# Decoder step on eight cores: weights and x of the odd layer's input projection begun in the stage ahead, sample padding left out, cache rows stored from the staging buffers, state stores moved

## The edit

Weight chunks 0 and 1 of `oi` and its first two tiles of x are loaded during `eo`, into the buffers of `even_w_out` and of the gates (`early`); for that GpSimd waits in `eo` until the output weights are split. In `oi` the thin product no longer waits for the split of the weights, GpSimd begins its split of chunk 1 after that of chunk 0, and of x only one tile is split ahead of the weights. The sample's time mixing leaves out its second chunk and three levels. The state stores are issued ahead of the last rows' store. The cache rows are stored from the staging buffers in `oi`, and the copies in window attention are gone.

```diff
 # project_in (oi)
-        wc = ctx.enter_context(nc.sbuf_tensor(f"{ph}_w", [P, RAW, KD, CW], FP32))
+        wc = early["w"] if early else ctx.enter_context(nc.sbuf_tensor(f"{ph}_w", [P, RAW, KD, CW], FP32))
...
-            for c in range(RAW):
+            for c in range(0 if early is None else RAW, RAW):
                 load(c)
...
+                    if early:
+                        pool.wait_ge(s["w_split"], c)
                     raw, high, low = wc[:, c % RAW, :, 0:cw], w_high[:, b, :, 0:cw], w_low[:, b, :, 0:cw]
...
-                pe.wait_ge(s["w_split"], c + 1)
+                if lo is None:
+                    pe.wait_ge(s[f"w_loaded{b}"], 16 * sum(len(w) for w, _ in chunks[b:c + 1:SLOTS]))
+                else:
+                    pe.wait_ge(s["w_split"], c + 1)
...
-            for t in split_order[0:4]:
-                split(t)
...
+            for t in split_order[0:1]:
+                split(t)
             split_w()
-            for t in split_order[4:]:
+            for t in split_order[1:]:
                 split(t)
...
-            for i, t in enumerate(split_order):
-                if i >= SLOTS:
-                    sp.wait_ge(s["x_split"], i - SLOTS + 1)
+            for i, t in enumerate(split_order[SLOTS:], SLOTS):
+                sp.wait_ge(s["x_split"], i - SLOTS + 1)
                 sp.dma_start(x_in[:, i % SLOTS, :, 0:x_rows(t)], ...)
 # time_mix (em)
+SAMPLE_LEVELS = 2
+        normed = lambda t: HP if t == NPT else UNITS
+        levels = lambda t: SAMPLE_LEVELS if t == NPT else L
+        def works(t, g):
+            return g == 0 or t < NPT
...
             for t in range(STEPS):
+                if t - 2 == NPT:
+                    store_state(NPT - 1, state_p_out, 0)
+                    store_state(NPT, state_s_out, 3)
                 if has(t - 2):
                     store(t - 2)
...
-            for t, (dst, slot) in ((NPT - 1, (state_p_out, 0)), (NPT, (state_s_out, 3))):
-                ...
...
             def level(t, lv):
+                if lv > levels(t):
+                    return
                 for g in range(2):
+                    if not works(t, g):
+                        continue
 # project_gated (eo)
+            sp.wait_ge(s["gated"], NT)
+            next_x(sp)
             store(NT - 1)
...
             gate(0)
+            pool.wait_ge(s["w_split"], KW)
             pool.wait_ge(s["old"], 16 * 3)
...
+                if t == 5:
+                    next_weights(pool)
 # window_attention
             for b in range(NB):
                 load(b)
-
-                if b == NB // 2:
-                    beside(sp)
 # odd_tiles
-        tiles = [(t * P, P, [(0, P, p1[t * P:(t + 1) * P, cols])]) for t in range(first, last)]
+        tiles = [(t * P, P, [(0, P, p1[t * P:(t + 1) * P, cols])] + kept_rows(t)) for t in range(first, last)]
...
+                if kv is not None:
+                    outs.append((row, NS, o[f"kv{w}_sample"][w - DT:, kv, part]))
 # decoder_step
-        def new_keys(eng):
-            for g, w in enumerate(WINDOWS):
-                for kv in range(2):
-                    ...
-                    eng.dma_start(o[f"kv{w}"][0:n, kv], p1[N_S - n:N_S, cols]).then_inc(kv_stored, 16)
+                def load_odd_w(eng):
+                    for c in range(SLOTS):
+                        eng.dma_start(odd_w[:, c], odd_chunks[c][0][0]...).then_inc(odd_in[f"w_loaded{c}"], 16)
+                def load_x1(eng):
+                    for i, t in enumerate(x_order[0:SLOTS]):
+                        eng.wait_ge(even_out[f"xT_stored{t % SLOTS}"], 16 * (t // SLOTS + 1))
+                        eng.dma_start(x1_in[:, i, ...], x1T[t, ...]).then_inc(odd_in[f"x_loaded{i}"], 16)
```

More of the change, by code:

```diff
@@ L97, in _, with project_in @@
                         sp.sem_clear(sem)
-def project_in(nc, ph, x_high, x_low, chunks, kept, x_source=None, ident=None, pad_rows=(), few=None, beside=(), mix=None, x_tiles=None):
+def project_in(nc, ph, x_high, x_low, chunks, kept, x_source=None, ident=None, pad_rows=(), few=None, beside=(), mix=None, x_tiles=None, early=None):
     NB, BESIDE = 6, 6
@@ L137, in project_in @@
         stage = ctx.enter_context(nc.sbuf_tensor(f"{ph}_stage", [P, NB, CW], FP32))
-        if x_source is not None or x_tiles is not None:
+        if early:
+            x_in = early["x"]
+        elif x_source is not None:
             x_in = ctx.enter_context(nc.sbuf_tensor(f"{ph}_x_in", [P, SLOTS, KD, P], FP32))
@@ L143, in project_in @@
         s = Sems(nc, ctx, ph, "one ident_zero ident w_high w0_high w0_low w_split tile_done even_out odd_out "
-                              "mu0 mu1 mix_in mix_out tap_in u_made tanh gate_mid gate_out x_high x_split x_loaded0 x_loaded1 " + " ".join(f"stored{i}" for i in range(NB)), kept)
+                              "mu0 mu1 mix_in mix_out tap_in u_made tanh gate_mid gate_out x_high x_split " + " ".join(f"stored{i}" for i in range(NB)), kept)
         block = ctx.enter_context(nc.Block())
-        first_x = [tile[0] // P for tile in chunks[0][1] if tile[0] is not None] if x_tiles is not None else []
-        split_order = first_x + [t for t in range(X_TILES) if t not in first_x] if x_tiles is not None else []
+        split_order = early["order"] if early else []
         def split_tile(t):
@@ L424 @@
 LEVELS = 6
+SAMPLE_LEVELS = 2
+assert DT == 2 ** (SAMPLE_LEVELS + 1)
 LD_SCALE = -0.6065306597126334
@@ L576, in has @@
             return 0 <= t < NT
+        normed = lambda t: HP if t == NPT else UNITS
+        levels = lambda t: SAMPLE_LEVELS if t == NPT else L
+        def works(t, g):
+            return g == 0 or t < NPT
         def level_count(t, lv, g):
-            return 2 * (L * t + lv - 1) + g + 1
+            return 2 * L * t + (lv if t == NPT else 2 * (lv - 1) + g + 1)
         def tx_count(t, lv, g):
-            return 2 * (LEVELS * t + lv) + g + 1
+            return 2 * LEVELS * t + (lv + 1 if t == NPT else 2 * lv + g + 1)
+        all_tx = lambda t: tx_count(t, levels(t), 0 if t == NPT else 1)
+        all_masked = lambda t: 4 * t + (2 if t == NPT else 4)
         turn_bank = {"b": PREP, "z": S_BANK, "k": S_BANK + 1, "r": U_BANK}
@@ L652, in _, with store_state @@
             sp.dma_start(p_sp[0:1, 0:SHIFT_W].rearrange("o (p n) -> (o p) n", n=P), first[0:FIRST_ROWS, 0, :]).then_inc(s["first_out"], 16)
+            def store_state(t, dst, slot):
+                sp.wait_ge(s["s_new"], index[t, 0 if t == NPT else 1] + 2)
+                for here, there in sides(slot, dst):
+                    sp.dma_start(there, here).then_inc(s["state_out"], 16)
             for t in range(STEPS):
+                if t - 2 == NPT:
+                    store_state(NPT - 1, state_p_out, 0)
+                    store_state(NPT, state_s_out, 3)
                 if has(t - 2):
@@ L663, in _ @@
                     next_rows(sp)
-            for t, (dst, slot) in ((NPT - 1, (state_p_out, 0)), (NPT, (state_s_out, 3))):
-                sp.wait_ge(s["s_new"], index[t, 0 if t == NPT else 1] + 2)
-                for here, there in sides(slot, dst):
-                    sp.dma_start(there, here).then_inc(s["state_out"], 16)
             for b in range(SLOTS):
@@ L720, in finish_a @@
             def finish_a(t):
+                n = normed(t)
                 pool.wait_ge(s["var"], t + 1)
-                g.tensor_tensor(rstd[:], var[:], half[:], ALU.pow).then_inc(s["rstd"], 1)
+                g.tensor_tensor(rstd[:, 0:n], var[:, 0:n], half[:, 0:n], ALU.pow).then_inc(s["rstd"], 1)
             def finish(t):
-                b = t % SLOTS
+                b, n = t % SLOTS, normed(t)
+                chunks_ = n // HP
+                yb, out = y[:, b, 0:HD * n], yout[:, b, 0:HD * n]
+                chunked = lambda ap: ap.rearrange("p (c n) -> p c n", c=chunks_)
+                of_units = lambda ap: ap.rearrange("p c (q d) -> p c q d", q=HP)
                 pool.wait_ge(s["ynorm"], t + 1)
                 pool.wait_ge(s["bonus"], t + 1)
-                g.tensor_tensor(by_chunk(y[:, b, :]), by_chunk(y[:, b, :]), param(GB), ALU.add)
+                g.tensor_tensor(chunked(yb), chunked(yb), each(par[:, GB, :], chunks_), ALU.add)
                 if t >= SLOTS:
                     pool.wait_ge(s[f"stored{b}"], 32 * (t // SLOTS))
[L732 to L735, removed]
+                share = chunked(bonus[:, t % BONUS_RING, 0:n]).unsqueeze(3).broadcast_to([P, chunks_, HP, HD])
+                do(g.tensor_tensor(of_units(chunked(out)), of_units(v_of(t)[:, 0:chunks_]), share, ALU.mult))
+                g.tensor_tensor(out, yb, out, ALU.add).then_inc(s["gated"], 1)
             shift(0)
@@ L817, in norm_a @@
             def norm_a(t):
-                yu = by_unit(y[:, t % SLOTS, :])
+                n = normed(t)
+                yu = y[:, t % SLOTS, 0:HD * n].rearrange("p (u d) -> p u d", d=HD)
                 dve.wait_ge(s["y_out"], index[t, 0 if t == NPT else 1] + 1)
```

(84 more changed lines are left out.)

15 lines of the change are left out of this document (6 added, 9 removed).

## The program it belongs to

```python
# layer 0 (even): RWKV-7 time mixing beside a short gated conv
p = x @ w_in
yA, shift_new, s_new = rwkv7_mix(pA, shift_prev, s0, *rw)     # a scan over the rows; the state s_new is an output
yB, conv_new = short_conv_mix(pB, conv_prev, conv_w)
x = layer_norm(ALPHA * x + concat([yA * silu(zA), yB * silu(zB)]) @ w_out)

# layer 1 (odd): dilated window attention, 3 groups of 8 heads x 64
p = x @ w_in                                                  # 1024 -> 5120 columns: q, k, v of 3 groups, gate
for g, (window, dilation) in enumerate(((128, 1), (512, 4), (2048, 16))):
    o, lse = dilated_window_attn(q[g], k[g], v[g], window, dilation)
    new_buf = stack([kcat, vcat])[-window:]                   # the K/V cache rows are an output
x = layer_norm(ALPHA * x + (merged o * silu(z)) @ w_out)
```

## The kernel as it stood

| | before |
|---|---|
| median of 3 runs | 2166.48 us (2161.76 to 2227.22) |
| profiled execution, its own time | 2168.76 us |
| its span, slowest of the 8 cores (core 1) | 2167.0 us |
| spans of the 8 cores | 2139.5 to 2167.0 us |
| busy: PE / DVE / POOL / ACT | 1785.2 / 903.6 / 682.8 / 405.5 us |
| input projection of layer 1, three products, PE | 140.6 + 140.1 + 139.7 us |
| its weight loads `oi_w<-in_odd_w_in` | 10 of 2048 KB, 10.0 us to landing (median) |
| its stores `s_p<-oi_stage` | 42 of 256 KB, 2.0 us to landing (median) |

### Its profile

One profiled execution on the slowest core, in us unless ns is written; L12 is line 12 of the kernel. 1 busy time (PEld: TensorE's weight loads), 2 busy tenths in 40 slices (PEclk: granted clock), 3 DMA queues, 4 the chain that ended last, 5 costly groups with the idle time before them and its releaser, 6 DMA issues. The chain is left out here.

```text
span 2167.0 us, 50601 instructions; the slowest of 8 cores (2139.5 to 2167.0 us)
## 1 busy us (share of the span) xinstructions
PE 1785.2 (82%) x22237; PEld 1572.6 (73%) x22237; DVE 903.6 (42%) x1845; ACT 405.5 (19%) x903; POOL 682.8 (32%) x385
## 2 busy tenths in 40 slices
PE   3899999999999669998989999299469999674344
PEld 3899999999999648877778788188357777563221
DVE  3422235334212156777777776555350000142133
ACT  1100000000111023433334333111120000042110
POOL 3022222101322042444434443554136466000101
PEclk9899999999999869999999999599789999896577
DMA  7744444333211272234343300355342333447512
GB/s 174 185 149 134 146 126 120 88 96 96 85 54 43 60 145 35 41 76 132 61 118 55 72 18 9 94 204 172 126 158 79 122 115 120 122 91 198 153 46 75
DMA packets 143637, 227.27 MB, mean 105 GB/s; under 512 B 24776, under 2 KB 92806, under 8 KB 143050
## 3 DMA queue, kind: packets, MB, share of 16 engines
q1 hardware_dynamic: 121590, 147.59, 24.0%
q0 software_dynamic: 17568, 56.01, 10.3%
q10 hardware_dynamic: 4260, 20.43, 3.1%
HBM read 156.82 MB, written 85.58 MB: 112 GB/s over the span
## 5 line engine op out<-in xcount | busy, mean ns | idle before, releaser
L228 PE MATMUL ei_ps<-ei_w_high,x_high 128*128 128x336 f32 (+4 forms) x1616 | 495.1, 306 | 39.6 <-DVEq L296 30.3
L228 PE MATMUL ei_ps<-ei_w_high,x_low 128*128 128x336 f32 (+4 forms) x1616 | 495.4, 307 | 0.0
L228 PE MATMUL ei_ps<-ei_w_low,x_high 128*128 128x336 f32 (+4 forms) x1616 | 494.9, 306 | 0.0
L228 PEld LDWEIGHTS ei_ps<-ei_w_high,x_high 128*128 128x128 f32 (+2 forms) x1616 | 297.8, 184 | 42.6 <-DVEq L296 30.3
L228 PEld LDWEIGHTS ei_ps<-ei_w_low,x_high 128*128 128x128 f32 (+2 forms) x1616 | 298.1, 184 | 1.8
L228 PEld LDWEIGHTS ei_ps<-ei_w_high,x_low 128*128 128x128 f32 (+2 forms) x1616 | 297.2, 184 | 1.8
L190 POOL TENSOR_TENSOR ei_w_high<-ei_w,ei_one 128x2688 fp32r<-128x2688 f32 (+1 forms) x13 | 54.2, 4169 | 504.3 <-PE ei_ps L228 495.2
L228 PE MATMUL oi_ps<-oi_w_high,x_high 128*128 128x512 f32 (+1 forms) x352 | 140.6, 399 | 6.0 <-POOL oi_w_low L193 6.0
L228 PE MATMUL oi_ps<-oi_w_high,x_low 128*128 128x512 f32 (+1 forms) x352 | 140.1, 398 | 0.0
L228 PE MATMUL oi_ps<-oi_w_low,x_high 128*128 128x512 f32 (+1 forms) x352 | 139.7, 397 | 0.0
L311 DVE TENSOR_TENSOR ei_stage<-ei_ps,ei_mu 128x336 f32<-128x336 f32 (+5 forms) x85 | 42.7, 502 | 178.7 <-PE ei_ps L228 144.2
(11 more groups left out here) (273 smaller groups left out, 3249.1 us busy)
## 6 DMA issues: line engine op xcount, KB each, us to landing
oi_w<-in_odd_w_in POOLq DMA_DIRECT2D x10, 2048.0 KB, 10.0
em_rkv<-s_p SPq DMA_DIRECT2D x32, 384.0 KB, 5.5
em_rkv<-s_p_before POOLq DMA_DIRECT2D x32, 384.0 KB, 6.5
s_p<-oi_stage SPq DMA_DIRECT2D x42, 256.0 KB, 2.0
s_p<-ei_stage SPq DMA_DIRECT2D x60, 168.0 KB
s_p_before<-ei_stage SPq DMA_DIRECT2D x60, 168.0 KB
ei_x_in<-in_xT SPq DMA_DIRECT2D x15, 512.0 KB, 6.4
out_kv_sample<-in_cache ACTq DMA_DIRECT2D x15, 512.0 KB
```

What stands on the lines that cost most here:

```text
L228: mm = nc.tensor.matmul(ps[n % NB][0:rows, 0:cw], x[:, k, lo:lo + rows], y[:, b, k, 0:cw], start=(k == 0 and i == 0), stop=(k == KD - 1 an ...
```

## On the chip

The edit saved 3.3% of the run time.

The changed kernel took 2096.65 us (median of 4 runs, 2094.11 to 2099.37) against 2170.48 us for the kernel before (4 runs). In some executions the cores of one die are granted a lower clock and the time is some per cent longer, so ratios and comparisons leave such runs out, here the one of 2227.22 us of the kernel before. The ratio is 0.9673, with a 95% interval of 0.9633 to 0.9713: 71 us less. The profiled execution took 2094.98 us; its slowest core was core 6, with a span of 2093.2 us, and the eight cores spanned 2077.0 to 2093.2 us.

A forecast was written before the change was run, and what follows sets the result against it. TensorE runs 82% of the span; the change acts on three stretches where it stands still. Gains of 16, 28 and 32 us, 4 us back: 2166.5 - 76 + 4 = 2094 us, range 2078 to 2114.

The forecast's parts named there:

- Window attention: In window attention, the 34.2 us wait on wa_k goes with the 5.5 MB of copies ahead of its loads: 32 us off.
- Time mixing: At the end of time mixing, fewer sample levels, half the normalisation and earlier state stores together take 16 us off.
- The three levels left out: In the sample tile, three levels (13.7 us) go, partly interleaved with the last prompt tile's recurrence: 8 us counted.
- The halved normalisation: At the end of time mixing, the sample's normalisation works on half the columns: about 3 us off its chain.
- the earlier state stores: At the end of time mixing, eight state stores move ahead of the last row store: 5 us off.
- Between the layers: With weights and x already there, full tiles begin some 8 us after the stage, at about 1562 instead of 1591: 28 us.
- The price: 4 MB of weights share DMA engines with the gated stage's loads, some 40 more stores leave the staging ring: 4 us back.
- The way to a slower kernel: Added stores hold the staging ring: 42 stores, each awaited 2.1 us, give back 88 us, about 2178 us; slower chance 0.01.

## Review

### Why the prediction was right in its time and wrong in one step

The time was forecast as 2094 us and measured as 2096.65 us. The main cause of the outcome is idle time of TensorE that was taken away in three places. The largest is window attention, which fell by 37.5 us: TensorE had stood still there for 34.8 us (median of the eight cores), waiting for loads behind 5.5 MB of copies. The end of time mixing gave 18.7 us and the passage between the layers 15.4. Two terms came out larger than forecast and one much smaller, so it is in part luck that the total came within 3 us.

- **Window attention, forecast 32 us, measured 37.5.** The forecast said that 5.5 MB of copies from DRAM to DRAM, issued among the block loads, fill the DMA engines and that TensorE's 34 us wait on `wa_k` goes with them. It did: idle time inside the stage fell by 33.4 us. TensorE's busy time fell by 3.9 us more, as its granted clock had been 0.50 in the ten microseconds in which that stop ended. With this change alone (cache rows stored from the staging buffers, no copies), window attention fell from 126.8 to 89.8 us and the kernel by 34 us (ratio 0.9844). With the copies kept and only issued after the loads, window attention fell as far, but the wait for sample attention grew from 14.2 to 38.7 us and the kernel gained 12 us. So the gain needs the copies away from both sets of loads. Their bytes are still moved (227.27 MB by DMA before and with this change alone), but during the input projection: the copied rows were already in its staging buffers, and storing them from there a second time cost that stage nothing (282.1 us against 282.0), where the DMA engines were busy 33% of the time before and 39% with the added stores. Copies from DRAM to DRAM issued there were not tried.
- **Time mixing, forecast 16 us, measured 18.7.** The three levels left out and the second chunk gave 12.5 us where 8 were counted. The stage's length scatters: its median over the cores was 587.2 to 590.5 us in the four kernels with the old mixing and 577.3 to 580.1 in the four with the new, so the saving is about 10 us. That the forecast took too much as hidden behind the last prompt tile is likely but not shown, as no run separates levels and chunk. The halved normalisation and the earlier state stores gave 6.2 us of the 8 counted: the last rows' store now waits for the state stores, from 1356.9 to 1359.2 us, which gives back 2.3 of the 5 us counted for them. With the changes of time mixing alone both differences were there again (10.9 and 6.2 us), but the kernel's time fell only by 9 to 14 us.
- **Between the layers, forecast 28 us, measured 15.4.** This is the step that failed: the forecast counted the whole earlier start of the full tiles as a gain and put the waits inside the stage at nothing. The start was right: full tiles began 7.5 us after the stage did, where 8 were forecast, and 27.6 us sooner after the stage ahead, where 28 were forecast (the forecast's own two times, 1562 and 1591 us, are 29 apart). But from there to its end the stage took 12.1 us longer. VectorE and ScalarE split all eleven tiles of x before they copy the first result, and the stage has six PSUM banks, which TensorE fills in 30.7 us. Before, five tiles were split when the full tiles began, and the last split ended 26.4 us later, in time. The change splits one tile ahead of the weights instead of four, so that one was split, and the last split ended 43.2 us later. TensorE stood still for 12.2 us on the slowest core, and for 12.0 to 13.6 us on the eight. (Counted from the stage's first matmul, the same sum is 31.7 us less ahead of the stage and 16.3 us more in it; 3.9 us of both are the small product of the sample rows, which now starts before the weights are split.) With the early weights and x alone the wait was 12.3 to 15.5 us and the kernel gained only 14 us. That kernel has no added stores, so the wait is not theirs.
- **The price, forecast 4 us for shared DMA engines and added stores.** The gated projection lost 1.2 us to the 4 MB loaded beside it. The real price was the wait just named. A part of it is contention: GpSimd's 2048 KB load of the next weights was issued at 1562.7 us, and the next tile of x took 7.6 us to land; ScalarE waited 13.1 us for it in all, at first because no buffer was free to load it into. With that load held back the tile landed in 3.7 us, the wait of ScalarE fell to 9.2 us and that of TensorE to 8.4 us. The Trainium skill says, in "DMA: Bandwidth & Descriptors", section "Issuing engines are not separate DMA queues", that transfers issued by different engines run on the same 16 DMA engines and interleave; the trace agrees, as the two loads came from GpSimd and SyncE and one slowed the other.
- **The way to a slower kernel.** I named 42 stores held for their landing, 88 us. With the cache stores alone TensorE never waited for the staging buffers, and the kernel was 34 us faster. TensorE's new wait is for the first copy into them, which comes late because of the splits ahead of it and not because of the stores.

The slow splits themselves show in two rows. A tile of x took VectorE 1.23 us by itself, and 8.04 and 10.08 us for the two that met GpSimd's two passes over weight chunk 1 (8.01 and 9.92 us). The timeline of VectorE in the changed kernel, over two short stretches, shows each of them:

```profile
1545.78 8.04 DVE L294 TENSOR_TENSOR x_low<-gates_in,x_high 128x1024 fp32r<-128x1024 f32 x1
...
1553.74 10.08 DVE L294 TENSOR_TENSOR x_low<-gates_in,x_high 128x1024 fp32r<-128x1024 f32 x1
```

and GpSimd beside them:

```profile
1544.72 8.01 POOL L193 TENSOR_TENSOR oi_w_high<-w_raw,oi_one 128x4096 fp32r<-128x4096 f32 x1 [7.52 <-DVEq L302]
1552.81 9.92 POOL L196 TENSOR_TENSOR oi_w_low<-w_raw,oi_w_high 128x4096 fp32r<-128x4096 f32 x1
```

The Trainium skill describes this in "SBUF — State Buffer", section "Who interferes with whom": a VectorE instruction with two SBUF inputs contends with a GpSimd instruction that reads SBUF, over a shared port pair that is an exclusive lock. The trace agrees: each delayed split ends 1.1 us after GpSimd's instruction, about the time of a free split, as if it had begun when that one ended. The two are 15.7 us longer than two free ones, an estimate from these rows of how much earlier the last split could have come; it is more than the 8.4 us of TensorE's wait that the collision of loads leaves, but no run took the slow splits away alone. The lock also bears on the half of the step that was right: GpSimd now waits until VectorE has made the low part of chunk 0, which took 4.50 us instead of 10.89.

### What to carry to other kernels

When a stage is made to start earlier, follow the engines through its first tiles until every buffer has gone round once: full tiles began 27.6 us sooner, and 12.1 us of it came back because the results could leave only behind the last split, which came only some 11 us sooner. Ask of a transfer not only how many bytes it moves but which loads it meets: the same 5.5 MB cost nothing as second stores out of SBUF in a stage where TensorE was the limit, and 37 us as copies from DRAM to DRAM where loads were. And when terms of a sum are checked one by one after a good forecast, a miss of half a term can turn up that the total hides.

### What the runs showed of the hardware

- An instruction of VectorE over 1024 columns with two inputs in SBUF took 1.23 us alone and as long as GpSimd's instruction when it met one: 8.04 us beside 8.01 and 10.08 beside 9.92. The 4.1 us mean in the kernel before looks like a rate, but it is that of three splits of 1.23, 10.05 and 1.21 us, one blocked and two free.
- With the copies from DRAM to DRAM behind the block loads, the DMA engines were 98% busy or more at 165 to 266 GB/s; while one weight load of 2048 KB and the x loads ran in `oi`, they moved 386 to 433 GB/s. The first stretch had packets of 2.4 KB in the mean and some loads among the copies, the second 3.9 KB, so direction and packet size are not told apart.
- After an idle stretch TensorE ran slower for some microseconds: from 1544.60 us its matmuls of 512 columns started 0.43 us apart, and from 1587.52 us again, against 0.23 us later in the stage. The granted clock was 0.50 at both starts (the lower level, 1.2 GHz) and 1.00 ten microseconds on. Each stop thus costs a little beyond its length: 3.9 us of busy time in window attention, where the stop was 34.8 us.
